# Packed experts: token rows gathered in two fp32r parts, norm rows loaded at the end of the stage

## The chip, the cores and the metric

One Trainium2 chip, one core of it. The time is the device time of one execution in microseconds; before the change it is 2597.52 us (median of three runs, 2591.91 to 2598.08). All inputs are fp32 and lie in the chip's main memory. The engines are called by their names in the profile: PE (TensorE, the matrix products), PEld (its loads of the stationary operand), DVE (VectorE), ACT (ScalarE), POOL (GpSimd) and SP (SyncE, which issues the loads of the weights).

## The reference, cut to what matters

256 tokens of width 1024 pass two layers of attention and routed experts, and then a second block of dense layers that the change leaves alone. The part that matters, once per layer with its own weights:

```python
def routed_moe(x, router_w, router_b, w_gate, w_up, w_down):     # x: 256 x 1024
    aff = jax.nn.sigmoid(xt @ router_w); sel = aff + router_b
    ...                        # best of 4 groups, two of its 4 experts, gates = aff normalised over the two
    for e in range(16):
        h = jax.nn.silu(xt @ w_gate[e]) * (xt @ w_up[e])         # 256 x 512
        y = y + gates[:, e:e + 1] * (h @ w_down[e])
# and around it:  x = layer_norm(ALPHA * x + ffn, ln_g[l, 1], ln_b[l, 1])
```

## The kernel before, in words

**Products in two parts.** TensorE multiplies fp32 numbers either exactly, as fp32, where one product runs as two records of the profile, or as fp32r with a shortened mantissa, one record. The kernel mostly splits an fp32 operand into a high fp32r part (a copy by ScalarE that rounds) and a low part (VectorE subtracts the high part from the original), and adds fp32r products of the parts. So a piece of weights that SP has loaded into a ring of six places is first copied by ScalarE (`expert_high`), then subtracted by VectorE (`expert_low`), and then used.

**Experts by rank.** The router's counts put the 16 experts of a layer in descending order of tokens. Experts 0 to 3 of that order (`DENSE = 4`) are computed for all 256 tokens. Experts 4 to 7 are computed for up to 128 chosen tokens, experts 8 to 15 (from `PACK = 8` on) for up to 64. For a packed expert the high and low parts of its 64 token rows stand side by side as the 128 columns of one stationary tile, so one pass of fp32r products serves both; `folded` adds the two halves later.

**The gather.** To bring the chosen tokens together, GpSimd writes a 0/1 matrix (`PICK`, tokens by slots, two halves of 128 tokens, line 729) and TensorE multiplies: for each of eight slices of 128 of the width, stationary is a 128x128 tile of the fp32 rows X, moving are the 64 (or 128) columns of PICK (`gathered`, lines 1204 to 1218). The result stands in one PSUM bank (6) for a packed expert. ScalarE copies it, rounded, as the high part into XTH (`picked_high`, line 1866), VectorE subtracts this from the bank for the low part (`picked_low`, line 2613), and both halves lie in XTH.

**The order.** Each engine's order is written out by hand, and semaphores join them. In the pass for expert i (loop at line 1310) TensorE does: up products of i (`up_picked`), the sum of expert i-2 into the output (`scattered`, line 1250), the gather for i+1 (`gathered`), gate products of i, `marks` (slot numbers for the scatter, and the gate column), down products of i-1, and a transpose or fold. ScalarE and VectorE have loops of the same shape (lines 1946 to 1973 and 2710 to 2737), with the splits of later weight pieces between. In the passes for experts 1 to 7 VectorE also multiplies rows of the `ada` matrices (`products`, FA in the profile), and TensorE adds them with 16 records of one column (`mod_sums`, line 1063): after up products of 2, and in `marks` of 4 and 8. XTL, the low part of x for the dense experts and of the picked rows of experts 4 to 7, is not read from expert 8 on; HTL's first half is last read by the down products of expert 6.

**Norm rows.** ROWB holds the two rows (gain and bias, each loaded to all 128 partitions) of the layer norm that follows. GpSimd issues the two loads at the start of each stage, as soon as the X of the stage before is scaled (lines 705 to 710, issued at 648). After the first expert stage GpSimd scales X by these rows (lines 732 to 745), after the second VectorE does (`residual_norm`, lines 2244 to 2247).

Of the kernel before, what the change touches and what calls it, by code (L numbers as in the profile page):

```python
# [13 lines left out]
P = 128  # L14
# [18 lines left out]
MOD_SUBS = {"moe1": (0, 1), "ffn00": (2,), "ffn01": (3,), "ffn10": (4, 5)}  # L33
DENSE = 4
PACK = 8
PIECE = 2048
N_PIECE = 6 * NE
MOD_SLOTS = (2, 4, 8)
# [223 lines left out]
def program(nc, a, out):  # L262
    items, plan, v2_end = make_plan(a)
    with ExitStack() as ctx:
# [11 lines left out]
        X = sb("X", [P, TT, D])  # L276
        XN = sb("XN", [P, TT, D])
        XT = sb("XT", [P, KD, T])
        ROWB = sb("ROWB", [P, 2, D])
        CON = sb("CON", [P, NCONST])  # L280
        COL = sb("COL", [P, ROW_TILES * P])
        MOD = sb("MOD", [P, 2, 72])
# [15 lines left out]

        WGH, WGL = (sb(n, [P, 2, 2 * KD * P], F32R) for n in ("WGH", "WGL"))
        XTH, XTL = (sb(n, [P, KD, T], F32R) for n in ("XTH", "XTL"))  # L300
        with nc.sbuf_tensor("AR", [P, NAR], F32) as AR:
            pass
        WDH, WDL = (sb(n, [P, 2, D], F32R) for n in ("WDH", "WDL"))
# [89 lines left out]
        SGM = XTF[:, 0:1024].rearrange("p (b f) -> p b f", b=2)  # L393
        HM = XTF[:, 1024:2048].rearrange("p (b f) -> p b f", b=2)
        PICK = XNF[:, 0:512].rearrange("p (b j s) -> p b j s", b=2, j=TT)
        TRI_IN = XNF[:, 0:256]
        RT = XNF[:, 512:896].rearrange("p (k e) -> p k e", k=12)
        RP = XNF[:, 896:944].rearrange("p (t g k) -> p t g k", t=TT, g=4)
# [157 lines left out]
        def marked(r, i):  # L556

            return (NE - DENSE + 1) * r.me + i - DENSE + 2
# [87 lines left out]
        def _(pool):  # L646
# [54 lines left out]
                nc.gpsimd.tensor_scalar(WGT[:, 2:4, m, :, :], v_, 1.0, 0.0, ALU.mult, ALU.add).then_inc(S("fold"), 1)  # L701

            pool.wait_ge(S("cols_done"), 1)
            for n, r in enumerate(plan):
                if r.kind in ("even", "moe", "odd"):
                    w = {"even": (0, 0), "moe0": (0, 1), "odd": (1, 0), "moe1": (1, 1)}[r.name]
                    if r.ln:
                        pool.wait_ge(S("x_ready"), r.ln)
                    ld(ROWB[:, 0, :], a["ln_g"][w[0], w[1]].partition_broadcast(P), "ln_load")
                    ld(ROWB[:, 1, :], a["ln_b"][w[0], w[1]].partition_broadcast(P), "ln_load")  # L710
                if r.name == "odd":

                    if r.n:
# [8 lines left out]
                if r.kind == "moe":  # L722
                    pool.wait_ge(S("m_prep"), 2 * r.me + 2)
                    pool.wait_ge(S("m_route"), 5 * r.me + 5)
                    for i in range(DENSE, NE):
                        if i >= DENSE + 2:
                            pool.wait_ge(S("m_marks"), marked(r, i - 3))
                        for j in range(TT):
                            ins = nc.gpsimd.tensor_scalar(PICK[:, i % 2, j, :], IOTA if i < PACK else IOTA2,  # L729
                                                          VT[:, j, i - 1:i], None, ALU.is_equal)  # L730
                        ins.then_inc(S("m_pick"), 1)
                if r.scaled_by_pool:
                    pool.wait_ge(S("ln_load"), 32 * (r.ln + 1))
                    pool.wait_ge(S("xt_ps"), 4 * (plan[n + 1].u + 1))
                    if plan[n + 1].kind == "moe":
                        pool.wait_ge(S("m_route"), 5 * plan[n + 1].me + 4)
                    else:
                        pool.wait_ge(S("x_low"), plan[n + 1].sb + KD // 2)
                    for t in range(TT):
                        nc.gpsimd.tensor_tensor(X[:, t, :], X[:, t, :], ROWB[:, 0, :], ALU.mult)\  # L740
                            .then_inc(S("scaled"), 1)
                    pool.wait_ge(S("scaled"), TT * (r.ln + 1))
                    for t in range(TT):
                        ins = nc.gpsimd.tensor_tensor(X[:, t, :], X[:, t, :], ROWB[:, 1, :], ALU.add)
                    ins.then_inc(S("x_ready"), 1)
# [41 lines left out]
        def _(pe):  # L787
# [286 lines left out]
            def moe(r):  # L1074
# [129 lines left out]
                def gathered(i):  # L1204

                    pe.wait_ge(S("m_pick"), picks + i - DENSE + 1)
                    if i == DENSE:
                        pe.wait_ge(S("x_ready"), r.ln)
                        pe.wait_ge(S("m_h"), units + unit(i - 1, 1) + 1)
                    if i >= DENSE + 3:  # L1210
                        pe.wait_ge(S("m_yl"), picks + i - 3 - DENSE + 1)
                    n = P if i < PACK else 64
                    for k in range(KD):
                        at = k * n
                        for j in range(TT):
                            ins = mm(PS[:, 6 + at // 512, at % 512:at % 512 + n], X[:, j, k * P:(k + 1) * P],
                                     PICK[:, i % 2, j, 0:n], start=j == 0, stop=j == 1)
                    ins.then_inc(S("m_xg"), 1)

                def marks(i):  # L1220

                    if i < DENSE:
                        pe.wait_ge(S("m_htl"), units + unit(i, 1) + 1)
                    elif i < PACK:
                        pe.wait_ge(S("m_h"), units + unit(i) + 1)
                    else:
                        pe.wait_ge(S("m_unit"), taken_count(r, i, 0))
                    if i in MOD_SLOTS:
                        mod_sums(turn + MOD_SLOTS.index(i), PS[:, 5, 320:320 + AW // P])
                    if i >= DENSE:  # L1230
                        col_ = [bc(MKR[:, j, i - 1:i], (P, P)) for j in range(TT)]
                        mm(PS[:, 5, 0:T], col_[0], TRI[:, :], start=True, stop=False, skip_group_check=True)
                        ins = mm(PS[:, 5, P:T], col_[1], TRI[:, 0:P], start=False, stop=True, skip_group_check=True)
                    if i < NE - 1:
                        for j in range(TT):
                            ins = mm(PS[:, 5, T:T + 1], PICK[:, (i + 1) % 2, j, :], GTR[:, j, i:i + 1],  # L1236
                                     start=j == 0, stop=j == 1)
                    ins.then_inc(S("m_marks"), 1)

# [328 lines left out]
        def _(act):  # L1568
# [265 lines left out]
            def moe(r):  # L1834
# [26 lines left out]
                def picked_high(i):  # L1861

                    x0 = (i % 2) * P
                    act.wait_ge(S("m_xg"), picks + i - DENSE + 1)
                    if i >= PACK:
                        f(XTH[:, :, x0:x0 + 64], PS[:, 6, :].rearrange("p (k s) -> p k s", s=64), ACT.Copy)\
                            .then_inc(S("m_xgh"), 1)
                        return
# [77 lines left out]
                for i in range(DENSE, PACK):  # L1946
# [2 lines left out]
                    picked_high(i + 1)  # L1949
                    after(i, "gate", 0)  # L1950
                    silu(i)
                    after(i, "gate", 1)
                    if i > DENSE:
                        after(i - 1, "down", 0)
# [186 lines left out]
        def _(dve):  # L2141
# [434 lines left out]
            def moe(r):  # L2576
# [31 lines left out]
                def picked_low(i):  # L2608

                    x0 = (i % 2) * P  # L2610
                    dve.wait_ge(S("m_xgh"), picks + i - DENSE + 1)
                    if i >= PACK:
                        tt(XTH[:, :, x0 + 64:x0 + P], PS[:, 6, :].rearrange("p (k s) -> p k s", s=64),
                           XTH[:, :, x0:x0 + 64].bitcast(F32), ALU.subtract).then_inc(S("m_xgl"), 1)
# [95 lines left out]
                for i in range(DENSE, PACK):  # L2710
# [11 lines left out]
                    if i > DENSE:  # L2722
                        after(i - 1, "down", 1)
                    products(i, 4)
                for i in range(PACK, NE):
                    after(i, "up", 0)
                    after(i, "up", 1)
                    if i < NE - 1:
                        picked_low(i + 1)
                    after(i, "gate", 0)  # L2730
                    after(i, "gate", 1)
# [306 lines left out]
```

## Time and profile before

| | |
|---|---|
| median of three runs | 2597.52 us |
| the profiled execution | 2606.41 us, span 2604.6 us |
| busy share of the span: PE, PEld, DVE, ACT, POOL | 89%, 79%, 67%, 45%, 9% |
| mean granted clock of TensorE | 0.934 |
| first expert stage, from about 225 us to 642 us | PE busy 386 of 417 us, granted clock 0.95 |
| second expert stage, from about 836 us to 1260 us | PE busy 385 of 424 us, granted clock 0.94 |
| bytes moved | 505.58 MB, mean 194 GB/s |

How to read it: the profile has one row for each instruction of an engine, with start and length in us from the span's start. PE's records overlap, since products are pipelined, so the pace of a run is read from start to start and not from the lengths. The granted clock is a share of 2.4 GHz and stands at 1.00 or 0.50 at any moment; a value between is a mean over the stretch. PEld's rows overlap PE's.

### The profile page before, as it was taken

How to read it: one execution, taken by the hardware profiler on the slowest of the kernel's cores; microseconds unless marked ns; L12 is line 12 of the kernel's file. 1: busy time of each engine (PE TensorE's matmuls, PEld its weight loads, DVE VectorE, ACT ScalarE, POOL GpSimd, SP SyncE). 2: the span in 40 equal slices, each digit the busy share in tenths (PEclk: the TensorE clock that was granted, in tenths of full speed). 3: DMA queues.
4: the chain of work that ended last, by engine and by line, in shares of the span. 5: the costliest groups of instructions: out<-in, count | busy, mean ns of one | idle time of the engine just before them, and what ended most of it. 6: DMA issues, size and time to landing. Idle time of an engine off the chain costs nothing.

```text
span 2604.6 us, 34126 instructions
## 1 busy us (share of the span) xinstructions
PE 2324.0 (89%) x13978; PEld 2052.5 (79%) x13978; DVE 1734.3 (67%) x2095; ACT 1177.1 (45%) x1352; POOL 228.8 (9%) x184
## 2 busy tenths in 40 slices
PE   5779899997878899999799896989989989888997
PEld 5667778886656787888699886779989988767997
DVE  2557557887475756888777668667758766466554
ACT  2354335675353334676443465343344344433442
POOL 6002001120200301220000012000000001000000
PEclk9788999998898899999799998989989999988999
DMA  7314668895402866898587432168858754204651
GB/s 198 130 54 166 239 218 289 294 335 208 150 1 89 311 226 217 308 317 311 170 292 262 153 146 93 53 203 294 273 168 293 264 186 146 96 18 143 200 183 65
DMA packets 241291, 505.58 MB, mean 194 GB/s; under 512 B 10351, under 2 KB 104369, under 8 KB 241136
## 3 DMA queue, kind: packets, MB, share of 16 engines
q1 hardware_dynamic: 216128, 417.84, 46.3%
q10 hardware_dynamic: 21456, 77.09, 8.4%
q0 software_dynamic: 3552, 8.47, 1.3%
q8 instruction: 111, 1.82, 0.3%
q14 instruction: 44, 0.36, 0.0%
HBM read 502.31 MB, written 1.05 MB: 193 GB/s over the span
## 4 chain that ended last, share of the span: by engine, by line
PE 41%; DVE 7%; ACT 3%; issue 1%; ACTq 0%; DVEq 0%
PE PS L1026 20%; PE PS L1041 9%; PE PS L867 5%; PE PS L827 3%; DVE WGL L2157 1%; DVE AR L2160 1%; PE PS L1063 1%; DVE X L2157 1%; DVE XN L2157 1%; ACT WGH L1631 1%; PE PS L1437 1%; DVE AR L2157 0%; PE PS L1070 0%; DVE XN L2154 0%; ACT XN L1587 0%
## 5 line engine op out<-in xcount | busy, mean ns | idle before, releaser
L2157 DVE TENSOR_TENSOR WGL<-ring,WGH 128x2048 fp32r<-128x2048 f32 x258 | 598.7, 2327 | 307.9 <-ACT WGH L1631 175.5
L1026 PE MATMUL PS<-XTH,WGH 128*128 128x256 f32 x1408 | 404.4, 287 | 6.6 <-DVE XTL L2157 6.6
L1026 PE MATMUL PS<-XTH,WGL 128*128 128x256 f32 x1408 | 402.4, 286 | 0.0
L1026 PE MATMUL PS<-XTL,WGH 128*128 128x256 f32 x1408 | 402.4, 286 | 0.0
L1026 PEld LDWEIGHTS PS<-XTH,WGH 128*128 128x128 f32 x1408 | 274.4, 195 | 12.2 <-issue 9.1
L1026 PEld LDWEIGHTS PS<-XTL,WGH 128*128 128x128 f32 x1408 | 274.4, 195 | 4.1 <-issue 1.0
L1026 PEld LDWEIGHTS PS<-XTH,WGL 128*128 128x128 f32 x1408 | 274.1, 195 | 0.0
L2157 DVE TENSOR_TENSOR WDL<-ring,WDH 128x1024 fp32r<-128x1024 f32 (+1 forms) x136 | 221.5, 1629 | 60.6 <-ACT WDH L1783 43.8
L1783 ACT ACTIVATE WGH<-ring 128x2048 fp32r<-128x2048 f32 x96 | 183.3, 1912 | 163.7 <-PE PS L1091 103.4
L1631 ACT ACTIVATE WGH<-ring 128x2048 fp32r<-128x2048 f32 (+1 forms) x74 | 138.5, 1876 | 206.8 <-PE PS L849 65.7
L1822 ACT ACTIVATE XN<-PS 128x256 f32<-128x256 f32 x88 | 33.9, 385 | 359.1 <-PE PS L1026 331.3
L867 PE MATMUL PS<-XTH,WGH 128*128 128x256 f32 (+1 forms) x552 | 165.7, 300 | 29.5 <-DVE WGL L2157 27.2
L1799 ACT ACTIVATE WGH<-ring 128x2048 fp32r<-128x2048 f32 x88 | 168.4, 1913 | 28.5 <-DVE FA L2160 18.6
L2160 DVE SCALAR_TENSOR_TENSOR FA<-FA,ST 128x1024 f32<-128x1024 f32 x126 | 161.3, 1280 | 27.5 <-DMA FA<-in_ada_w 26.2
L867 PE MATMUL PS<-XTL,WGH 128*128 128x256 f32 (+1 forms) x552 | 159.6, 289 | 0.0
L867 PE MATMUL PS<-XTH,WGL 128*128 128x256 f32 (+1 forms) x552 | 159.2, 288 | 0.0
L2157 DVE TENSOR_TENSOR XN<-XN,PS 128x256 f32<-128x256 f32 x88 | 36.9, 419 | 165.1 <-ACT XN L1822 164.9
L867 PEld LDWEIGHTS PS<-XTH,WGH 128*128 128x128 f32 (+1 forms) x552 | 108.6, 197 | 41.2 <-DVE WGL L2157 29.9
L2157 DVE TENSOR_TENSOR W3L<-ring,W3H 128x2048 fp32r<-128x2048 f32 x48 | 114.5, 2386 | 34.6 <-ACT W3H L1783 34.6
L729 POOL TENSOR_SCALAR XN<-XN 128x128 f32<-128x128 f32 x48 | 84.5, 1770 | 522.7 <-PE PS L1236 454.2
L1783 ACT ACTIVATE WDH<-ring 128x2048 fp32r<-128x2048 f32 x48 | 91.9, 1915 | 70.3 <-PE PS L1091 19.5
L1804 ACT ACTIVATE WDH<-ring 128x1024 fp32r<-128x1024 f32 x88 | 93.2, 1059 | 65.9 <-PE PS L1041 65.9
(505 smaller groups left out, 5231.0 us busy)
## 6 DMA issues: line engine op xcount, KB each, us to landing
FA<-in_ada_w ACTq DMA_DIRECT2D x144, 512.0 KB, 6.3
ring<-in_moe_w_up SPq DMA_DIRECT2D x64, 1024.0 KB, 7.3
ring<-in_moe_w_gate SPq DMA_DIRECT2D x64, 1024.0 KB, 7.5
ring<-in_moe_w_down SPq DMA_DIRECT2D x64, 1024.0 KB, 6.9
ring<-in_ffn_w_gate SPq DMA_DIRECT2D x44, 1024.0 KB, 5.7
ring<-in_ffn_w_up SPq DMA_DIRECT2D x44, 1024.0 KB, 9.5
ring<-in_ffn_w_down SPq DMA_DIRECT2D x44, 1024.0 KB, 7.1
ring<-in_hyb_w_in SPq DMA_DIRECT2D x10, 1152.0 KB, 6.6
```

The costliest lines, as they stand in the source:

```text
L729: ins = nc.gpsimd.tensor_scalar(PICK[:, i % 2, j, :], IOTA if i < PACK else IOTA2, VT[:, j, i - 1:i], None, ALU.is_equal)
L827: ins = mm(PSY[:, t, 512 * h:512 * h + 512], x_[:, k0 + k, t * P:(t + 1) * P], w_[:, k, 512 * h:512 * h + 512], start=p == r.n_proj and k ...
L867: ins = mm(PS[0:w, f % banks, 0:T], w_[:, k, j * P:j * P + w], x_[:, k, :], start=k == 0 and q == 0, stop=k == KD - 1 and q == 2)
L1026: ins = mm(PS[:, 4 + b, m * T:(m + 1) * T], w_[:, b, w], x_[:, k, :], start=k == 0 and q == 0, stop=k == KD - 1 and q == 2)
L1041: ins = mm(PSY[:, t, 512 * h:512 * h + 512], h_[:, b, t * P:(t + 1) * P], w_[:, b, 512 * h:512 * h + 512], start=first and q == 0, stop=la ...
L1631: f(hi, raw, ACT.Copy).then_inc(S("piece_hi"), 1)
L1783: f(hi, raw, ACT.Copy).then_inc(S("m_hi"), 1)
L1799: f(WGH[:, b, :].rearrange("p (k f) -> p k f", f=P), gu, ACT.Copy).then_inc(S("hi_gu"), 1)
L1804: f(WDH[:, b, :], dn, ACT.Copy).then_inc(S("hi_dn"), 1)
L1822: f(SG[:, j % 2, :], PS[:, 4 + j % 2, 0:T], ACT.Silu).then_inc(S("silu"), 1)
L2157: return V.tensor_tensor(out_, x_, y_, op)
L2160: return V.scalar_tensor_tensor(out=out_, in0=x_, scalar=s, in1=y_, op0=o1, op1=o2)
```

## The change

X is split once per layer into a high part XGH and a low part XGL, and for experts 9 to 15 (`PARTS = PACK + 1`) the gather multiplies each part by a 0/1 matrix in fp32r: 32 one-pass products into two PSUM banks (high rows in bank 6, low rows in bank 7) in place of 16 fp32 products into one. ScalarE then copies both banks at once into the two halves of XTH, and VectorE's subtraction goes for these experts. XGH takes the memory of ROWB, XGL that of XTL, the new 0/1 matrix PICKR the first half of HTL. So ScalarE makes XGH in the pass for expert 5; VectorE makes XGL after its last step of expert 7, once the gate products of expert 7 have read XTL; GpSimd makes the pick of expert 9 after the second down product of expert 6; and the norm rows of both expert stages are loaded after the last gather of the stage, when XGH is free. Expert 8 is still gathered in the old way.

```diff
+PARTS = PACK + 1
...
-        ROWB = sb("ROWB", [P, 2, D])
+        with nc.sbuf_tensor("ROWB", [P, 2, D], F32) as ROWB:
+            pass
+        XGH = sb("XGH", [P, TT, D], F32R)
...
+        XGL = XTL[:, :, :].rearrange("p (t k) d -> p t (k d)", t=TT)
+        PICKR = HTL[:, 0, :].rearrange("p (b j s) -> p b j s", b=2, j=TT)
...  # GpSimd
+            def norm_rows(r):
...  # the two loads that stood at the start of each stage, unchanged
             for n, r in enumerate(plan):
-                if r.kind in ("even", "moe", "odd"):
+                if r.kind in ("even", "odd"):
+                    norm_rows(r)
...
                     for i in range(DENSE, NE):
                         if i >= DENSE + 2:
                             pool.wait_ge(S("m_marks"), marked(r, i - 3))
+                        if i == PARTS:
+                            pool.wait_ge(S("m_used"), N_PIECE * r.me + PIECE_AT[PACK - 2, "down", 1] + 1)
                         for j in range(TT):
-                            ins = nc.gpsimd.tensor_scalar(PICK[:, i % 2, j, :], IOTA if i < PACK else IOTA2,
+                            ins = nc.gpsimd.tensor_scalar((PICK if i < PARTS else PICKR)[:, i % 2, j, :],
+                                                          IOTA if i < PACK else IOTA2,
                                                           VT[:, j, i - 1:i], None, ALU.is_equal)
                         ins.then_inc(S("m_pick"), 1)
+                    pool.wait_ge(S("m_xg"), (NE - DENSE) * (r.me + 1))
+                    norm_rows(r)
...  # TensorE, gathered(i)
+                    if i >= PARTS:
+                        pe.wait_ge(S("xg_parts"), 2 * (r.me + 1))
+                        for k in range(KD):
+                            for b, part in ((6, XGH), (7, XGL)):
+                                for j in range(TT):
+                                    ins = mm(PS[:, b, k * 64:(k + 1) * 64], part[:, j, k * P:(k + 1) * P],
+                                             PICKR[:, i % 2, j, 0:64], start=j == 0, stop=j == 1)
+                        ins.then_inc(S("m_xg"), 1)
+                        return
...  # ScalarE, picked_high(i), and in the pass for expert 5
+                    if i >= PARTS:
+                        f(XTH[:, :, x0:x0 + P].rearrange("p k (b s) -> p k b s", b=2),
+                          PS[:, 6:8, :].rearrange("p b (k s) -> p k b s", s=64), ACT.Copy).then_inc(S("m_xgl"), 1)
+                        return
...
+                    if i == DENSE + 1:
+                        act.wait_ge(S("x_ready"), r.ln)
+                        f(XGH[:, :, :], X[:, :, :], ACT.Copy).then_inc(S("xg_parts"), 1)
...  # VectorE, between the passes of experts 7 and 8
+                dve.wait_ge(S("xg_parts"), 2 * r.me + 1)
+                dve.wait_ge(S("m_used"), base + PIECE_AT[PACK - 1, "gate", 1] + 1)
+                tt(XGL, X[:, :, :], XGH[:, :, :].bitcast(F32), ALU.subtract).then_inc(S("xg_parts"), 1)
                 for i in range(PACK, NE):
...
-                    if i < NE - 1:
+                    if i + 1 < PARTS:
                         picked_low(i + 1)
```

## Rows read from the trace of the kernel before

**Rows 1.** Busy time by stretch: us, PE, PEld, DVE, ACT, POOL, clock, DMA share.
```profile
472.00:620.00 148.00, 147.15 (x844) 128.00 (x843) 125.97 (x91) 107.27 (x90) 22.11 (x10) 0.99 0.86 309
```
**Rows 2.** PE in order of time, expert 9: start, length, line, out<-in, count.
```profile
495.89 3.68 PE L1216 MATMUL PS<-XN,X 128*128 128x64 f32 x32
499.38 0.48 PE L1100 MATMUL PS<-WDH,XTH 128*128 128x512 f32 x1
...
503.25 0.22 PE L1233 MATMUL PS<-TRI,MKR 128*128 128x128 f32 x1
503.31 0.55 PE L1236 MATMUL PS<-XN 128*128 128x1 f32 x4
```
**Rows 3.** PE in order of time, projection with 100 columns.
```profile
683.41 0.27 PE L849 MATMUL PS<-WGH,XTL 128*128 128x100 f32 x1
683.52 0.27 PE L849 MATMUL PS<-WGH,XTH 128*128 128x100 f32 x1
```
**Rows 4.** ACT in order of time: copies of a gather, 1024 and 512 elements.
```profile
408.57 1.03 ACT L1869 ACTIVATE XTH<-PS 128x1024 fp32r<-128x1024 f32 x1 [1.60 <-PE PS L1216]
...
499.60 0.60 ACT L1866 ACTIVATE XTH<-PS 128x512 fp32r<-128x512 f32 x1 [1.44 <-PE PS L1216]
```
**Rows 5.** DVE in order of time, experts 7 and 8, first layer.
```profile
456.80 0.68 DVE L2157 TENSOR_TENSOR XTH<-PS,XTH 128x512 fp32r<-128x512 f32 x1
...
471.64 2.67 DVE L2160 SCALAR_TENSOR_TENSOR FA<-FA,ST 128x1024 f32<-128x1024 f32 x2
474.23 2.28 DVE L2157 TENSOR_TENSOR WDL<-ring,WDH 128x2048 fp32r<-128x2048 f32 x1
...
478.63 0.68 DVE L2157 TENSOR_TENSOR XTH<-PS,XTH 128x512 fp32r<-128x512 f32 x1
```
**Rows 6.** PE in order of time, experts 7 and 8, first layer.
```profile
459.74 0.62 PE L1199 MATMUL PS<-WGH,HTH 128*128 128x512 f32 x2
...
465.89 0.60 PE L1163 MATMUL PS<-CON,XT 128*128 128x128 f32 x4
...
471.82 3.68 PE L1216 MATMUL PS<-XN,X 128*128 128x64 f32 x32
...
479.07 1.84 PE L1063 MATMUL PS<-ONES,FA 128*128 128x1 f32 x16
```
**Rows 7.** PE in order of time, expert 8, second layer.
```profile
1082.59 3.68 PE L1216 MATMUL PS<-XN,X 128*128 128x64 f32 x32
```
**Rows 8.** DVE in order of time, expert 7, second layer.
```profile
1084.94 1.28 DVE L2160 SCALAR_TENSOR_TENSOR FA<-FA,ST 128x1024 f32<-128x1024 f32 x1 [1.25 <-DMA FA<-in_ada_w]
```
**Rows 9.** POOL in order of time: a pick of two halves.
```profile
463.29 4.52 POOL L729 TENSOR_SCALAR XN<-XN 128x128 f32<-128x128 f32 x2 [18.43 <-PE PS L1236]
```
**Rows 10.** Busy time and clock by stretch, columns as in rows 1.
```profile
371.30:375.50 4.20, 0.04 (x2) 0.04 (x1) 2.36 (x2) 1.69 (x1) 1.18 (x2) 0.71 0.61 232
375.50:379.00 3.50, 3.50 (x8) 2.76 (x9) 0.00 (x0) 0.00 (x0) 0.00 (x0) 0.50 0.68 227
...
471.80:475.30 3.50, 3.50 (x33) 3.48 (x32) 3.40 (x3) 1.69 (x1) 0.00 (x0) 1.00 0.92 332
...
479.10:481.40 2.30, 2.30 (x23) 2.30 (x21) 2.16 (x2) 2.30 (x3) 0.00 (x0) 1.00 1.07 362
...
482.30:485.70 3.40, 3.40 (x10) 2.63 (x9) 2.25 (x4) 0.00 (x0) 2.69 (x2) 0.50 0.92 327
...
678.90:684.10 5.20, 5.20 (x50) 5.20 (x48) 2.29 (x1) 1.91 (x1) 0.00 (x0) 1.00 0.63 256
...
1314.60:1316.40 1.80, 1.80 (x19) 1.80 (x18) 1.01 (x3) 1.43 (x2) 0.00 (x0) 1.00 0.95 238
1316.40:1322.00 5.60, 5.60 (x37) 5.09 (x37) 4.42 (x6) 1.93 (x2) 0.00 (x0) 1.00 0.87 312
```
**Rows 11.** PE in order of time, the ada sums of expert 2.
```profile
291.53 3.58 PE L1063 MATMUL PS<-ONES,FA 128*128 128x1 f32 x16 [7.07 <-DVE FA L2160]
```
**Rows 12.** Busy time by stretch at the stage's start, columns as in rows 1.
```profile
270.00:280.00 10.00, 8.53 (x42) 6.68 (x41) 8.05 (x8) 4.59 (x6) 0.00 (x0) 1.00 1.04 393
```
**Rows 13.** DVE in order of time, expert 1.
```profile
283.39 1.28 DVE L2160 SCALAR_TENSOR_TENSOR FA<-FA,ST 128x1024 f32<-128x1024 f32 x1 [3.28 <-DMA FA<-in_ada_w]
```

More of the change, by code:

```diff
@@ L703, in _ @@
             pool.wait_ge(S("cols_done"), 1)
-            for n, r in enumerate(plan):
-                if r.kind in ("even", "moe", "odd"):
[L706 to L710, printed above, removed]
+            def norm_rows(r):
+                w = {"even": (0, 0), "moe0": (0, 1), "odd": (1, 0), "moe1": (1, 1)}[r.name]
+                if r.ln:
+                    pool.wait_ge(S("x_ready"), r.ln)
+                ld(ROWB[:, 0, :], a["ln_g"][w[0], w[1]].partition_broadcast(P), "ln_load")
+                ld(ROWB[:, 1, :], a["ln_b"][w[0], w[1]].partition_broadcast(P), "ln_load")
+            for n, r in enumerate(plan):
+                if r.kind in ("even", "odd"):
+                    norm_rows(r)
                 if r.name == "odd":
@@ L1235, in marks @@
                         for j in range(TT):
-                            ins = mm(PS[:, 5, T:T + 1], PICK[:, (i + 1) % 2, j, :], GTR[:, j, i:i + 1],
+                            pick = PICK if i + 1 < PARTS else PICKR.bitcast(F32)
+                            ins = mm(PS[:, 5, T:T + 1], pick[:, (i + 1) % 2, j, :], GTR[:, j, i:i + 1],
                                      start=j == 0, stop=j == 1)
@@ L2610, in picked_low @@
                     x0 = (i % 2) * P
-                    dve.wait_ge(S("m_xgh"), picks + i - DENSE + 1)
+                    dve.wait_ge(S("m_xgh"), (PARTS - DENSE) * r.me + i - DENSE + 1)
                     if i >= PACK:
```

## The prediction

> **What bounds the kernel now.** I read the stretches first, then the order of time on TensorE inside one of them, then the other engines' rows around the one place where the change adds a wait. The stretch of the packed experts (about 472 to 620 us in the first expert stage, the same again near 1090 to 1240 in the second) shows TensorE busy for 147 of 148 us at a granted clock of 0.99, VectorE and ScalarE with 22 and 41 us to spare [rows 1]. So here only what TensorE does, or is made to wait for, counts. Inside a gather [rows 2] the 32 records of its 16 fp32 products follow each other every 0.109 us (495.89 to 499.38, 3.49 us), though each streams 64 columns only. The reader should see the same pace elsewhere: one-pass fp32r products of 100 columns start every 0.11 us [rows 3]. A product with a new 128x128 stationary tile never comes faster than about 0.11 us in a run of its kind; its columns are not what it waits for.
>
> **The gather's products.** Before: 16 products, 32 records, 3.49 us. After: 32 one-pass products (8 slices, two parts, two token halves), each with its own stationary tile of 128 columns. At the pace of the 100-column run [rows 3] that is 32 x 0.11 = 3.5 us: nothing saved. The lower bound is the one-pass product of 128 columns that was followed after 0.06 us (503.25 to 503.31 [rows 2]), with its successor's tile loaded under a longer product; 32 x 0.06 = 1.9 us would save 1.6 us a gather, 22 us over 14 gathers (experts 9 to 15, two layers). The upper bound is +1 us in all. I take 0, since the 100-column run is the nearer row: a run, the same dtype, a new tile each time. The Trainium skill (TensorE: Matmul & The Clock Gate, Back-to-back issue gap) gives some 60 cycles for products of up to 64 columns where nothing else binds; by that a gather would take 32 x 25 ns = 0.8 us and the sum would fall by 38 us, an estimate from that page. The 100-column run speaks against it with its 0.11 us [rows 3].
>
> **The copies out of PSUM.** ScalarE's copy grows from 512 to 1024 elements, 0.60 to about 1.03 us, fourteen times [rows 4]; VectorE's subtraction of 0.68 us (478.63 [rows 5]) goes fourteen times, 9.5 us. Neither is on the path: the expert's weight products follow a gather without a pause, and the copy's reader comes over 4 us after it (499.38 to beyond 503.31 [rows 2]). Cost 0; without that cover the copy would cost 0.4 us each, 6 us, and no row shows a wait that the spared subtraction ends.
>
> **Splitting X.** The high part is one ScalarE copy of 2048 elements (about 1.9 us) during expert 5. It delays what ScalarE feeds VectorE: the subtraction at 456.80 ends at 457.48, its reader starts at 459.74 [rows 5, 6], 2.3 us of cover. Cost 0, up to 1.9 us per layer if half of it is used up elsewhere. The low part is the step that bites. VectorE comes to it, in its order, only after the last two ada products of expert 7 (471.64 plus 2.67 us = 474.3 [rows 5]); a subtraction of 2048 elements takes 2.28 us (474.23 [rows 5]), so it ends at 476.6. TensorE stands before the gather of expert 9 at 471.82 [rows 6], and this now waits for the low part: 4.8 us. In the second layer the last ada product ends at 1084.94 + 1.28 = 1086.2, the split at 1088.5, and the gather would have begun at 1082.59 [rows 7, 8]: 5.9 us. Queued behind that wait on TensorE is everything of expert 8 and after; since TensorE is the bound, both waits are paid: 10.7 us. Bounds: 0, were the split early enough, to 14 us if ScalarE's copy delays VectorE too. VectorE's own later work moves 2.3 us and is still ahead of a TensorE that stood still longer.
>
> The pick of expert 9 on GpSimd now waits for the second down product of expert 6, which ends about 465.9 (the transpose after it begins at 465.89 [rows 6]); two selections take 4.5 us [rows 9], so 470.5, before 471.82. Cost 0, about 1 us if they start late; it would lie under the split's wait in any case.
>
> **The clock after those two waits.** TensorE idle for 4.2 us at 371.3 is followed by 3.5 us at 0.50, the 1.2 GHz level [rows 10]; a wait of 4.8 or 5.9 us will be too. At that level 16 load-bound one-column records took 3.58 us, at the upper one 1.84 [rows 6, 11], 0.109 us more each. The 32 products of the gather then cost 32 x 0.109 = 3.5 us more, and one stretch of 512-column products behind it runs low as from 482.3 to 485.7 [rows 10]: 3.4 us that do 1.7 us of work, 1.7 us lost. 5.2 us each, 10.4 us. Bounds: 0 to 14.
>
> **The clock in the other twelve gathers.** The two-pass gather of 64 columns left the clock at 1.00 (471.8 [rows 10]). The new one fills the same 3.5 us with half as many columns passing. Rows on either side: 5.2 us of one-pass products of 100 columns kept 1.00 (678.9); 1.8 us of one-column products between dense ones kept it (1314.6 and the 5.6 us behind it); 2.3 us of one-column products with the marks behind them did not: the clock was at 0.50 from 482.3 to 485.7 [rows 10]. The new gather is longer than the stretch that fell and thinner than the one that held, so I expect most to fall, some to be lucky: four in five, at 1.7 us each: 12 x 0.8 x 1.7 = 16.3 us. Bounds: 0 to 12 x 3.4 = 41 us (a fall that also takes half of the gather itself, 16 x 0.109 = 1.7 us more).
>
> **The norm rows.** Two loads of 512 KB leave the beginning of each expert stage. There the DMA engines are full (share 1.04 from 270 to 280), VectorE waits 3.28 us for an ada row at 283.39 [rows 12, 13], and TensorE stands 7.07 us until the ada sums at 291.53 [rows 11]. 1 MB at 393 GB/s is 2.6 us; I take 2.5 us per layer, -5 us, between 0 and -8 (with clock time given back). They come after the gather of expert 15 instead, with experts 14 and 15 still to be computed before the residual norm reads them (the first layer's waiter is GpSimd's scaling, the second's VectorE's). Two experts of some 18 us hide loads of a few us: cost 0; 2.6 us per layer if weights are held up by them. On GpSimd's queue they stand behind all picks, and nothing waits for that queue in between.
>
> **Sum.** 0 + 10.7 + 10.4 + 16.3 - 5.0 = +32.4 us. The profiled execution took 2606.41 us (span 2604.6), so its like would take 2638.8. The median of the runs is 8.9 us under it; the same sum on 2597.52 gives 2630.
>
> **Rivals.** (1) *The clock holds in the gathers*, as with 100 columns; the two waits and their low stretches stay: 10.7 + 10.4 - 5 = +16, 2613.5. For it: the 100-column row. Against: 64 columns at the same pace carry a third less. (2) *One-pass products run faster than the stationary tiles suggest*, 0.06 us each: place, the 14 gathers; price, -22 us; it decides once a product takes less than about 0.08 us (32 x 0.03 x 14 = 13 us saved, the waits and their low stretches nearly paid for). The gather is then dense and the clock holds: -22 + 10.7 + 2 x 1.7 - 5 = -13, 2584.5, faster than before. For it: the 0.06 us [rows 2]; against: the 100-column run [rows 3]. The page named above would put the product lower still. (3) *The split is not late* (VectorE gets there sooner, or the gather is held by something else already) and the clock holds, so that the change doesn't do what it says, for the gather is no shorter: -5, 2592.5. Against it: VectorE's order [rows 5, 8]. (4) *Every gather falls, and part of it runs low itself*: 10.7 + 10.4 + 41 - 5 = +57, 2654.5.
>
> **How the numbers follow.** The forecast has 0.60 (its own range 2618 to 2642), rivals 0.15, 0.08, 0.07 and 0.10. A measurement of this kernel tells about 0.3% (7.8 us) from no change: faster is rival 2, 0.08; the same is rival 3 and a scrap of rival 1, 0.08; slower the rest, 0.84. The range from 2605 to 2648 takes in the forecast and rival 1, and leaves out rivals 2 and 3 and most of rival 4.
>
> **What would show it.** Right: the gathers' products at about 0.11 us and 3.5 us in all at full clock; a wait of 5 to 6 us before the first new gather of each layer, released by VectorE's write of XTL; granted clock 0.50 for some 3 to 4 us behind most gathers, the packed stretch's mean near 0.93 in place of 0.99; the wait for the ada sums shorter by 2 to 3 us. Wrong: a gather under 2.5 us (rival 2 and a faster kernel); a clock of 0.99 in the packed stretch (rival 1); no wait before the gather of expert 9 (rival 3); weights landing late at the stage's end.

## The result and the profile after

The kernel after takes 2630.64 us (median of four runs, 2629.49 to 2638.43) against 2597.8 (median of four runs, one more than in the table of the kernel before): ratio 1.0135, 95% interval 1.0108 to 1.0162, which is 28 to 42 us more. Forecast: 2630, range 2605 to 2648. Its profiled execution took 2629.88 us (span 2628.1).

TensorE around the first new gather of each layer, a later gather (522 us), and the ada sums of expert 2 (columns as in [rows 2]; what it waited for stands in brackets):

```profile
287.92 3.57 PE L1077 MATMUL PS<-ONES,FA 128*128 128x1 f32 x16 [6.98 <-DVE FA L2191]
...
468.54 0.61 PE L1274 MATMUL PS<-YL,SEL 128*128 128x512 f32 x2
473.83 0.61 PE L1231 MATMUL PS<-HTL,XGH 128*128 128x64 f32 x2 [4.68 <-DVE XTL L2188]
474.25 0.61 PE L1231 MATMUL PS<-HTL,XTL 128*128 128x64 f32 x2
...
480.65 0.77 PE L1114 MATMUL PS<-WGH,XTH 128*128 128x512 f32 x1
...
522.30 0.30 PE L1231 MATMUL PS<-HTL,XGH 128*128 128x64 f32 x2
522.44 0.39 PE L1231 MATMUL PS<-HTL,XTL 128*128 128x64 f32 x2
522.67 0.39 PE L1231 MATMUL PS<-HTL,XGH 128*128 128x64 f32 x2
...
525.79 0.48 PE L1114 MATMUL PS<-WGH,XTH 128*128 128x512 f32 x1
...
1101.23 0.60 PE L1231 MATMUL PS<-HTL,XGH 128*128 128x64 f32 x2 [5.21 <-DVE XTL L2188]
```

A gather at full clock runs from 522.30 to 525.79: 3.49 us, as long as the old one [rows 2], two products every 0.22 us. The first gather of each layer waits 4.68 and 5.21 us for XTL, and is then at half pace (two products in 0.42 us, 6.8 us in all). The wait ahead of the ada sums is as it was, 6.98 against 7.07 us [rows 11].

VectorE at the same places (columns as in [rows 5]):

```profile
279.78 1.28 DVE L2191 SCALAR_TENSOR_TENSOR FA<-FA,ST 128x1024 f32<-128x1024 f32 x1 [2.87 <-DMA FA<-in_ada_w]
...
468.82 2.67 DVE L2191 SCALAR_TENSOR_TENSOR FA<-FA,ST 128x1024 f32<-128x1024 f32 x2
471.41 2.28 DVE L2188 TENSOR_TENSOR XTL<-X,XGH 128x2048 fp32r<-128x2048 f32 x1
```

The split stands where [rows 5] let it be expected, behind the two ada products, and TensorE starts as it ends (473.7). The ada row of expert 1 still comes late, by 2.87 against 3.28 us [rows 13].

Stretches (columns as in [rows 1]):

```profile
472.00:620.00 148.00, 146.16 (x774) 127.25 (x775) 107.88 (x75) 97.71 (x79) 20.44 (x12) 0.89 0.81 284
471.90:485.50 13.60, 11.66 (x44) 10.63 (x45) 6.19 (x3) 2.01 (x2) 0.00 (x0) 0.50 0.58 209
526.50:529.90 3.40, 3.40 (x10) 2.62 (x9) 2.77 (x2) 1.52 (x2) 0.00 (x0) 0.50 1.01 386
1099.90:1113.60 13.70, 12.37 (x45) 11.24 (x46) 5.59 (x3) 2.72 (x2) 0.00 (x0) 0.50 0.50 179
1134.00:1140.90 6.90, 6.90 (x21) 5.71 (x21) 2.46 (x2) 2.80 (x2) 0.00 (x0) 0.51 1.03 410
```

TensorE is as busy as before, but at a mean clock of 0.89 in place of 0.99 [rows 1]. From within each wait on, the clock is at the 1.2 GHz level for 13.6 us; behind five of the six later gathers of the first layer it is there for 3.4 us, and in the second layer, from the last us of three of the six on, for 6.8 us. A us of TensorE's work at that level counts as half a us lost (a product of a gather takes 0.21 us there and 0.11 us at full clock). So: waits 9.9; (11.66 + 12.37) / 2 = 12.0 behind them; 5 x 1.7 + 3 x 3.4 = 18.7 at the other gathers; together 40.6 us. Laid side by side, the same instructions of both traces (from the output products ahead of the gather of expert 9 to the last pass but one) fall behind by 18.5 us in the first layer and 20.7 in the second: 39.2. Such lateness in these two stretches stands below as "lost in the packed stretches"; it is read from the one profiled execution of each kernel, while the medians are of four to eleven runs.

### The profile page after: what moved, and what is told of

Its sections match the earlier page's. It is cut to its first block, busy times and chain, and to the rows that moved or that the text cites. A ratio compares the mean times of both kernels' runs of the same rounds, so it can differ in the third digit from the quotient of the medians.

```text
span 2628.1 us, 34122 instructions
## 1 busy us (share of the span) xinstructions
PE 2336.1 (89%) x13978; PEld 2057.9 (78%) x13978; DVE 1730.8 (66%) x2083; ACT 1187.5 (45%) x1354; POOL 198.6 (8%) x184
## 4 chain that ended last, share of the span: by engine, by line
PE 40%; DVE 7%; ACT 3%; issue 1%; ACTq 0%; DVEq 0%
PE PS L1040 19%; PE PS L1055 9%; PE PS L881 5%; PE PS L841 3%; DVE WGL L2188 1%; DVE AR L2191 1%; PE PS L1077 1%; DVE X L2188 1%; DVE XN L2188 1%; ACT WGH L1655 1%; PE PS L1461 1%; DVE XTL L2188 1%; DVE AR L2188 0%; PE PS L1084 0%; DVE XTH L2247 0%
## 5 line engine op out<-in xcount | busy, mean ns | idle before, releaser
L1055 PE MATMUL PS<-WDH,HTH 128*128 128x512 f32 x352 | 110.6, 395 | 0.0
```

Source lines behind the costliest of these rows:

```text
L1055: ins = mm(PSY[:, t, 512 * h:512 * h + 512], h_[:, b, t * P:(t + 1) * P], w_[:, b, 512 * h:512 * h + 512], start=first and q == 0, stop=la ...
```

## The experiments

| kernel | median, us | ratio to before, 95% | lost in the packed stretches, us |
|---|---|---|---|
| after | 2630.6 | 1.0135 (1.0108 to 1.0162) | 39.2 |
| early split | 2624.3 | 1.0107 (1.0090 to 1.0123) | 25.5 |
| 128 columns | 2620.0 | 1.0088 (1.0075 to 1.0101) | 15.9 |
| early split and 128 columns | 2607.3 | 1.0036 (1.0024 to 1.0049) | -2.0 |
| before, wait only | 2619.4 | 1.0089 (1.0075 to 1.0103) | 17.1 |
| before, split unused | 2600.2 | 1.0016 (1.0004 to 1.0028) | -0.1 |
| before, 32 columns | 2617.1 | 1.0072 (1.0059 to 1.0086) | 17.5 |
| before, late norm rows | 2597.7 | 1.0001 (0.9992 to 1.0010) | 0.1 |

**Early split.** The three lines that make XGL move up in VectorE's pass for expert 7:

```diff
...  # the lines added; the same three are gone from behind products(i, 4)
                     hidden_low(i)
+                    if i == PACK - 1:
+                        dve.wait_ge(S("xg_parts"), 2 * r.me + 1)
+                        dve.wait_ge(S("m_used"), base + PIECE_AT[PACK - 1, "gate", 1] + 1)
+                        tt(XGL, X[:, :, :], XGH[:, :, :].bitcast(F32), ALU.subtract).then_inc(S("xg_parts"), 1)
```

> The kernel after, with one thing moved: VectorE's subtraction that makes XGL stands right behind its last step of the gate half of expert 7, ahead of the last weight split and the ada products of that pass. Theory (the late split costs twice, as a wait of 4.7 and 5.2 us before the first new gather of each layer, and as the low clock from that wait on): the waits fall under 1 us, the granted clock from the start of that gather stays at 1.00 or falls only behind it, as behind the other gathers; 2630.6 - 9.9 - 10.4 + 2 x 1.7 = 2614. Rival A (the wait is only time that TensorE would have waited for weights a little later): the waits go and the time stays at 2628 to 2633. Rival B (the low clock there comes from the products of the gather, not from the wait): only the waits go, 2621. Rival C (VectorE's later weight splits, now behind the subtraction, become the wait): a wait of about 2 us on WDL or HTL appears a few us later, 2618 or more.

The waits are gone: TensorE goes from the output products into the gather without a pause. Its order of time and its clock:

```profile
467.74 0.62 PE L1274 MATMUL PS<-YL,SEL 128*128 128x512 f32 x2
468.19 0.30 PE L1231 MATMUL PS<-HTL,XGH 128*128 128x64 f32 x2
```
```profile
471.20:478.00 6.80, 6.80 (x20) 5.54 (x20) 5.74 (x4) 2.93 (x2) 0.00 (x0) 0.50 0.73 241
...
1095.80:1102.60 6.80, 6.80 (x21) 5.62 (x21) 5.76 (x4) 2.78 (x2) 0.00 (x0) 0.50 0.78 240
```

But 6.8 us at the lower level stay in each layer, now at the end of and behind a gather that nobody waited for: this gather falls like the others, but for twice the 3.4 us that the theory put on it. (The other gathers fall in ten cases of twelve in this execution, against eight.) The median falls by 6.3 us, nearer rival B (2621) than the theory, and less than the 13.7 that the packed stretches of the profiled execution give back. With runs from 2617.9 to 2632.1 here and from 2629.5 to 2638.4 in the kernel after, the medians don't tell the two figures apart.

**128 columns.** As many products, tiles and banks, but twice the moving columns in seven of the eight slices:

```diff
+                                    w = P if k < KD - 1 else 64
-                                    ins = mm(PS[:, b, k * 64:(k + 1) * 64], part[:, j, k * P:(k + 1) * P],
-                                             PICKR[:, i % 2, j, 0:64], start=j == 0, stop=j == 1)
+                                    ins = mm(PS[:, b, k * 64:k * 64 + w], part[:, j, k * P:(k + 1) * P],
+                                             PICKR[:, i % 2, j, 0:w], start=j == 0, stop=j == 1)
```

> The kernel after, with 128 moving columns in place of 64 in the gather's products of seven of the eight slices (the second half of each result is overwritten by the next slice). As many products, stationary tiles, dtype and banks as before; the late split stays. Theory (the twelve other gathers lose their clock because as many products pass with half as many columns): gathers last 3.5 us as before at the full clock, the low stretches of 3.4 or 6.8 us behind them go, those after the two waits stay; 12 x 0.8 x 1.7 = 16 us less, 2614; the mean clock of the packed stretch rises to some 0.97. Rival A (what lowers the clock is fp32r, the second bank or the new order of ScalarE's copy): clock and time as in the kernel after, 2629 to 2632. Rival B (one-pass products of 128 columns are slower than those of 64): the gather lasts over 4 us and the time is above 2631.

TensorE in the gather of expert 10, and stretches:

```profile
506.14 0.39 PE L1232 MATMUL PS<-HTL,XTL 128*128 128x128 f32 x2
506.36 0.39 PE L1232 MATMUL PS<-HTL,XGH 128*128 128x128 f32 x2
506.59 0.39 PE L1232 MATMUL PS<-HTL,XTL 128*128 128x128 f32 x2
```
```profile
472.00:620.00 148.00, 143.32 (x809) 125.84 (x808) 116.11 (x81) 104.07 (x85) 23.28 (x12) 0.97 0.85 306
478.00:488.20 10.20, 9.89 (x39) 9.31 (x40) 4.57 (x3) 1.02 (x1) 0.00 (x0) 0.50 0.63 232
```

Two products still take 0.22 us, and no low stretch is left behind a later gather; only the 10.2 us behind the wait remain in this stretch (10.3 us in the second layer). That fp32r, the second bank or ScalarE's larger copy lowers the clock is excluded as the cause of the falls behind the later gathers: all three are still there. The time is 2620.0 where 2614 had been expected; the packed stretches give back 23.3 us, the median 10.6.

**Both edits.**

> Both edits at once: the subtraction that makes XGL early, and 128 moving columns in the gather. Theory: what is left of the change is a gather of the same length, spared work of VectorE off the path, and the norm rows: 2630.6 - 20 - 16 = 2594, within 0.3% of the kernel before and up to 5 us under it. Rival A (there is a third cost, such as the copy of X by ScalarE, the pick of expert 9 or late weights at the stage's end): 2600 or more, with a wait that the kernel before doesn't have. Rival B (the two costs overlap: the clock that the wait lowers would have been lost anyhow): the savings of the two single edits don't add, and this kernel is more than 5 us above what their sum gives.

```profile
472.00:620.00 148.00, 146.63 (x850) 127.89 (x848) 125.28 (x87) 111.68 (x92) 24.34 (x12) 1.00 0.89 321
```

In the profiled execution the packed stretches are back (clock 1.00, nothing lost), yet the runs stay 9.3 us above before. As medians, the two savings alone come to less than both edits together, the other way round than rival B had it: -6.3 and -10.6 alone, -23.3 together. The 6.4 us between are within the spread of these medians. The traces show some 3.4 of them: the wait and the thin gather are each enough to lower the clock around the first gather (10.2 and 6.8 us of low clock a layer with one of them, 13.6 with both, none with neither). Rival A's 2600 or more came true, and one wait that it asks for is in this trace, ScalarE's copy of X (next experiment), for 1.6 us in all. Against the profiled execution of the run "split unused" below (2598.8 us) its own (2604.3 us) falls behind and catches up in steps of some 0.5 to 2 us, 5.8 in sum, mostly in stages that neither edit touches.

**Wait only, and split unused.** Both take the kernel after with the old fp32 gather (`PARTS = NE`); the first keeps the late split and TensorE's wait for it, the second has the early split and no wait. The pick of expert 9 stays where it was in both; GpSimd's wait for the split ahead of the norm rows is not printed here:

```diff
-PARTS = PACK + 1
+PARTS = NE
...  # wait only, in gathered(i)
+                    if i == PACK + 1:
+                        pe.wait_ge(S("xg_parts"), 2 * (r.me + 1))
```

> The kernel after with the old gather: X is split at the same place and as late, TensorE still waits for the low part before the gather of expert 9, but the gather is then the fp32 one of 16 products from X, and the parts are read by nobody. So of the change only the wait (with what the clock does behind it) and the late norm rows are left. Theory (the wait costs 10 us in all and the low clock behind it about 5 us a layer, whatever the gather): waits of 4.7 and 5.2 us, some 10 us at the 1.2 GHz level from each of them on, no low stretch behind the later gathers; 2598 + 10 + 10 = 2618. Rival A (the low clock behind the wait is that of the one-pass gather, so that a dense gather gets the clock back at once): 2598 + 10 + 2 x 1.7 = 2611 or less. Rival B (what follows would have waited for weights anyhow): 2598 to 2603.

> As the run with the wait only, but the low part is made early (behind VectorE's last step of the gate half of expert 7) and TensorE doesn't wait for it: the old fp32 gather with the split of X as spare work on ScalarE and VectorE, and the late norm rows. It tells where the 9 us come from by which the kernel with both repairs (early split, 128 moving columns) is still above the kernel before. Theory A (the split is hidden, and the 9 us are the clock that one-pass gathers lose in some executions): 2597 to 2600, as before. Theory B (the 1.9 and 2.3 us of the split hold up TensorE through ScalarE or VectorE): 2602 or more, with waits on XTH or the weights' low parts in the passes of experts 5 to 8 that the kernel before doesn't have.

TensorE and stretches of the run with the wait only:

```profile
473.38 7.06 PE L1241 MATMUL PS<-XN,X 128*128 128x64 f32 x32 [5.05 <-DVE XTL L2190]
```
```profile
472.10:482.30 10.20, 8.92 (x37) 8.56 (x38) 6.23 (x4) 0.60 (x1) 0.00 (x0) 0.50 0.66 226
500.00:620.00 120.00, 119.45 (x688) 103.96 (x686) 104.05 (x76) 91.24 (x78) 19.92 (x10) 1.00 0.90 317
```

The wait costs what the theory said (2618 expected, 2619.4; the profiled execution was the fastest of the five, 2610.0): waits of 5.05 and 5.42 us lower the clock for 10.2 and 13.7 us under the old gather too, and the later gathers hold 1.00.

The split alone loses nothing in the packed stretches, but it isn't free. TensorE, ScalarE and VectorE of the run "split unused" from the pass for expert 5 to that for expert 6, then VectorE in the kernel before:

```profile
420.25 0.47 PE L1106 MATMUL PS<-WDH,XTH 128*128 128x512 f32 x1 [0.54 <-issue]
```
```profile
413.65 1.91 ACT L1983 ACTIVATE XGH<-X 128x2048 fp32r<-128x2048 f32 x1
```
```profile
417.39 2.29 DVE L2189 TENSOR_TENSOR W3L<-ring,W3H 128x2048 fp32r<-128x2048 f32 x1 [1.99 <-ACT W3H L1808]
```
```profile
416.50 2.29 DVE L2157 TENSOR_TENSOR W3L<-ring,W3H 128x2048 fp32r<-128x2048 f32 x1 [0.20 <-ACT W3H L1783]
```

ScalarE's copy of X puts off the high part of the next weights, VectorE waits 1.99 us for that in place of 0.20, and TensorE stands 0.54 us before the up products of expert 6 and is 0.8 us later from there on. This pause is in both layers of all six kernels with the split and in none without: a part of theory B, 1.6 us in all. The split and the late norm rows come to 2.7 us (interval 1.0 to 7.3), so they don't account for the 9.3 us of both edits; some 6 to 7 us of those stay open.

**32 columns.** The kernel before, with half the columns in its fp32 gather:

```diff
+                            w = n if i <= PACK else 32
-                                     PICK[:, i % 2, j, 0:n], start=j == 0, stop=j == 1)
+                                     PICK[:, i % 2, j, 0:w], start=j == 0, stop=j == 1)
```

> The kernel before, whose fp32 gather takes 32 moving columns in place of 64 for experts 9 to 15 (it leaves out the rows of half of the slots). No fp32r, no second bank, no split, no wait: 32 records of 32 columns each, as many columns in all as the one-pass gather streams. Theory (the low clock behind the gathers is a matter of how few columns pass while as many stationary tiles are loaded): gathers of 3.5 us still, at the full clock, and low stretches behind most of the gathers of experts 9 to 15; 14 x 0.8 x 1.7 = 19 us more, 2612 to 2620. Rival A (the cause is in fp32r or in the two banks): the clock stays, 2596 to 2600. Rival B (with half the columns the products come faster than every 0.11 us): gathers under 3 us and a time under 2595.

```profile
493.70:497.10 3.40, 3.40 (x31) 3.32 (x29) 3.40 (x3) 2.74 (x3) 0.00 (x0) 1.00 0.11 37
497.10:503.90 6.80, 6.80 (x21) 5.54 (x21) 2.93 (x3) 2.51 (x2) 0.00 (x0) 0.50 1.04 404
...
1118.30:1121.70 3.40, 3.40 (x10) 2.62 (x10) 2.32 (x2) 0.60 (x1) 0.00 (x0) 0.50 1.03 408
```

No split, no fp32r in the gather, no second bank, no wait, and the clock falls at the end of or behind four of the seven gathers of 32 columns in the first layer and all seven in the second. At full clock the products come every 0.112 us at 32, 64 and 128 columns alike, and every 0.213 us at the lower level.

**Late norm rows.** The kernel before, with `norm_rows(r)` of the expert stages behind the last gather, as in the change.

> The kernel before, with only the norm rows of the expert stages loaded after the last gather of the stage in place of at its start. Theory of the prediction (the two loads hold up the rows of ada by 2.5 us a layer, and TensorE waits for the sums): 2597.8 - 5 = 2593, with the wait of 7.07 us before the ada sums of expert 2 near 4.5 us. Rival A (the wait is set by what the DMA engines have to carry of weights and ada rows; the loads only fill them earlier): the wait stays at 7 us, the time between 2595 and 2598. Rival B (late, they hold up the weights of experts 14 and 15): 2600 or more, with a wait on weights in the last two passes.

TensorE, VectorE and the stretch at the stage's start:

```profile
291.98 2.29 PE L1068 MATMUL PS<-ONES,FA 128*128 128x1 f32 x10 [6.46 <-DVE FA L2165]
```
```profile
283.84 1.28 DVE L2165 SCALAR_TENSOR_TENSOR FA<-FA,ST 128x1024 f32<-128x1024 f32 x1 [2.58 <-DMA FA<-in_ada_w]
```
```profile
270.00:280.00 10.00, 8.53 (x42) 6.69 (x41) 7.82 (x8) 3.97 (x5) 0.00 (x0) 1.00 1.00 358
```

No gain: 1.0001. The bytes moved at this place fall from 393 to 358 GB/s [rows 12], but the DMA engines are still full (1.00 after 1.04). TensorE's wait is 0.6 us shorter here, which is no sign of a gain: the profiled executions of "32 columns" and "order alone", with the loads at the start of the stage, have 5.35 and 6.13 us at the same place, and in the second layer the wait is longer with late rows than before, 7.67 against 7.34 us.

**Pairs.** If the tiles and not the columns set the pace, one gather can serve two experts. From the kernel before: experts 8 and 9, 10 and 11, ... in one fp32 gather of 128 columns, in the passes of 7, 9, 11 and 13.

```diff
...  # the width and places of the results, and an earlier signal
-                                     PICK[:, i % 2, j, 0:n], start=j == 0, stop=j == 1)
+                                     PICK[:, i % 2, j, :] if i < PACK else PICK[:, :, j, 0:64],
+                                     start=j == 0, stop=j == 1)
...
-                    if DENSE <= i < NE - 1:
+                    if DENSE <= i < PACK - 1 or PACK - 1 <= i < NE - 1 and i % 2:
                         gathered(i + 1)
...  # the rows of the odd experts go to XTL; copies, subtractions and waits to match
```

> The kernel before with the packed experts gathered two at a time (8 with 9, 10 with 11, and so on): 16 fp32 products of 128 moving columns, 64 of each expert, in the passes of experts 7, 9, 11 and 13, so that each stationary tile is loaded once for two experts; the rows of the odd ones stand in XTL. If a gather's time is that of its stationary tiles and not of its columns, the gather for two lasts 3.5 us as the one for one did, and four of eight go in each layer: 2598 - 2 x 4 x 3.5 = 2570. Rival A (columns do count: 128 take twice as long as 64): the gather lasts 7 us, 2598. Rival B (the weights, at 309 GB/s in this stretch, can't come faster): TensorE waits on the split weights in the later passes, 2580 to 2590. Rival C (a pair's rows come late, since its picks are needed one pass earlier): a wait before the gather, or on ScalarE's copies behind it, 2575 to 2598.

2583.3 us, ratio 0.9947 (0.9933 to 0.9960): faster than both kernels, but by 14 us where 28 had been expected. TensorE, then stretches, then VectorE and ScalarE:

```profile
492.15 3.73 PE L1221 MATMUL PS<-XN,X 128*128 128x128 f32 x32
495.64 0.48 PE L1104 MATMUL PS<-WDH,XTL 128*128 128x512 f32 x1
```
```profile
472.00:620.00 148.00, 140.83 (x729) 118.34 (x728) 127.04 (x94) 106.52 (x90) 29.44 (x10) 0.97 0.91 322
```
```profile
528.92 2.29 DVE L2168 TENSOR_TENSOR W3L<-ring,W3H 128x2048 fp32r<-128x2048 f32 x1 [2.29 <-ACT W3H L1789]
```
```profile
526.66 0.42 ACT L1904 ACTIVATE HTH<-XT 128x256 fp32r<-128x256 f32 x1 [4.40 <-DVE XT L2168]
526.99 1.90 ACT L1789 ACTIVATE W3H<-ring 128x2048 fp32r<-128x2048 f32 x1
```

The gather for two takes 3.49 us (rival A is out), but TensorE is now idle for 7 of 148 us, 2.24 of them at the stage's end, and the clock is at 0.97. The time lies in the range that rival B gave (2580 to 2590), but the next run leaves the loading of the weights as it is and still wins. The two engines that split the weights wait for each other in turn: ScalarE sits 4.4 us until VectorE has written the hidden rows XT, then makes W3H, and VectorE sits 2.29 us for that.

**Pairs with ScalarE's order changed, and that order alone.**

```diff
                     packed_silu(i)
-                    packed_high(i)
                     after(i - 1, "down", 1)
+                    packed_high(i)
```

> The kernel with pairs, with ScalarE's order changed in the passes of the packed experts: it makes the high part of the next piece of weights before, not after, the copy of the hidden rows that waits for VectorE. In the kernel with pairs TensorE is busy for 140.8 of 148 us of the packed stretch, 6.3 less than before, and VectorE sits 2.29 us in most passes until ScalarE's high part of the next piece is there, while ScalarE sits 2.6 to 4.4 us for VectorE. Theory (the 14 us missing from the 28 forecast for the pairs went into this chain of VectorE and ScalarE): VectorE's waits of 2.29 us on the high parts go, TensorE is busy for 146 us or more of the same stretch, 2583.3 - 2 x 6 = 2571. Rival A (the bound behind TensorE is the loading of weights, DMA share 0.91 in this stretch): 2580 to 2584, with ScalarE waiting for the pieces to land. Rival B (the clock falls where the gathers were): the busy time rises and the clock falls, 2575 to 2580.

> The kernel before with ScalarE's order changed in the same way and nothing else. Theory (there TensorE is the bound, busy for 147.15 of 148 us, and that chain is off the path): no change, 2596 to 2600. Rival (the order hides a cost in the kernel before as well): 2594 or less.

Pairs with the new order: 2565.3 us (2571 expected), ratio 0.9880 (0.9865 to 0.9895), 31 us under before. The order alone: 2588.6 us, 0.9971 (0.9957 to 0.9985): its rival was right. The stretch of the first kernel, its waits of VectorE from 500 to 600 us (us in all, times, longest), then TensorE at the end of the stage, one row of the kernel before and two of the second kernel:

```profile
472.00:620.00 148.00, 143.74 (x753) 122.49 (x751) 130.92 (x98) 114.31 (x96) 30.35 (x10) 0.97 0.92 337
```
```profile
DVE WDL L2168 <- ACT WDH L1789: 4.4, 3, 1.5
```
```profile
621.97 0.94 PE L1250 MATMUL PS<-YH,SEL 128*128 128x512 f32 x2 [2.24 <-DVE YL L2160]
```
```profile
617.66 0.70 PE L1250 MATMUL PS<-YH,SEL 128*128 128x512 f32 x2 [1.22 <-DVE YL L2160]
625.98 0.70 PE L1250 MATMUL PS<-YH,SEL 128*128 128x512 f32 x2 [2.62 <-DVE YL L2160]
```

In the first, the stage ends some 16.5 us earlier in each layer than in the kernel before (side by side), against some 6 for the pairs without it. The end of the stage now lies within that stretch: of TensorE's 4.26 idle us, 4.15 are its two waits for YL there (1.53 and 2.62), and VectorE's waits of 2.29 us are gone (the longest is 1.5). In the second nearly nothing is gained inside the packed stretch (1.7 us over both layers), as the theory had it; the gain is in the last two passes (4.0 and 4.1 us), where TensorE had waited 2.24 us for YL and now waits 1.22, and gets there sooner.

## Why the prediction was right, and where it was not

**Right: the gather is no shorter.** 0 was taken for the products from the row of 100 columns [rows 3]; they came at 0.112 us, 3.49 us a gather. The 0.06 us of [rows 2] did not carry over to a run of short products. The Trainium skill (TensorE: Matmul & The Clock Gate, LDWEIGHTS) gives P / 1.2 ns for loading a stationary tile of P columns, by which 128 columns take an estimated 107 ns. The pace of the products agrees at the upper level with 0.112 us, and is 0.213 us at the lower; the profile's row of a single load is longer, 0.19 us at the upper level, and these rows overlap.

**Right: the split is late.** Predicted waits of 4.8 and 5.9 us, measured 4.68 and 5.21; that it is VectorE's order and nothing else is shown by the early split, where both waits are gone. The larger copies out of PSUM and the pick, taken at nothing, cost nothing that both edits show (-2.0 us in the packed stretches, with all of them in).

**Within its bounds, but not nothing: ScalarE's copy of X.** It was put at 0, "up to 1.9 us per layer", and measured 0.8 us a layer. The cover that the prediction read (456.80 to 459.74 [rows 5, 6]) is that of the pass for expert 7; the copy runs in the pass for expert 5, where VectorE already waits 0.20 us for ScalarE in the kernel before.

**Right in size, too simple in its cause: the clock behind the waits.** 10.4 was predicted, 12.0 read. The mean clock of the packed stretch came out lower than forecast, 0.89 in place of 0.93. The sum booked this term to the wait. The wait is enough for it (wait only), but so is the thin gather behind it (early split): taking away either leaves part of it. The size holds, the reason for it is half of the story.

**Right: the clock in the other gathers.** 16.3 predicted from four falls in five at 1.7 us; it was 18.7, from eight falls in twelve, of which the three of the second layer lasted twice as long: fewer falls and longer ones, so part of the nearness is luck. The cause, half the columns in the same time, is shown from both sides: 128 columns end the falls, 32 columns under fp32 bring them about.

**Wrong: the norm rows.** The step "1 MB at 393 GB/s is 2.6 us; I take 2.5 us per layer, -5 us" failed: it measured 0 (ratio 1.0001), inside the range from 0 to -8 that was kept for it. Its premise was that bytes taken out of a full stretch come back as time for the ada rows. The stretch stayed full, and TensorE's wait ahead of the ada sums changed by no more than it does between executions.

**How the sum came out at 2630 all the same.** Without the norm rows it would have been 37.4, and 39.2 were lost in the packed stretches, with 1.6 more for ScalarE's copy of X. The medians show 32.8 (28 to 42), so the 8 us between are within the interval. The two profiled executions are only 23.5 us apart: that of the kernel before took 8.9 us more than its median, and in the stages outside the packed stretches the same work met a lower clock there (0.91, 0.89 and 0.95 in the three parts, against 0.92, 0.91 and 0.96 in the kernel after). So the nearness of 2630 to 2630.64 is luck in part, misses that cancel; the mechanism and the place of the loss are shown.

**Open.** Why both edits together are 9.3 us above before, with nothing lost in the packed stretches of the profiled execution and 1.6 us explained by ScalarE's copy of X. "128 columns" and "wait only" also rise by 6 and 5 us more than their stretches lose. The clock is lower too: the five runs of both edits had a mean granted clock of 0.935 to 0.937, the 17 of the kernel before beside them 0.937 to 0.944, and at 0.937 three of the latter took 2598.0 to 2603.0 us, two of the former 2603.8 and 2604.3; so the clock goes with a part of it. What lowers it in the other stages is not shown.

## What to carry to other kernels

Where each product brings a new 128x128 stationary tile, count tiles, not columns (here up to 128 of them): dropping columns or passes saves nothing, while filling the columns (two experts in one gather) saves whole gathers. A run of load-bound products that is thinned out can cost the clock of the dense work behind it, and a wait of some 5 us on the bounding engine cost another 4.5 to 6 us in clock (half of the 8.9 to 12.4 us that TensorE worked at the lower level from it on). When such an engine gets shorter, look at once at which pair of others waits for each other by their written order: here one swapped line was worth 8 us alone and some 17 on top of the pairing.

## What was not expected of the hardware

- 128 moving columns cost no more time than 32 or 64 (0.112 us a product), and held the clock at 1.00 where 64 one-pass columns lost it.
- The pace of products bound by their tiles halves with the clock: 0.213 us at the 1.2 GHz level, for fp32 and fp32r alike.
- Taking 35 GB/s of loads out of a full 10 us stretch (393 to 358) left the DMA engines' busy share at 1.00 (1.04 before), and the time as it was.
